# A gain vector loaded as 16 contiguous rows and transposed on TensorE, in a fused mixer, attention and expert layer

## The edit

`ln_mix_g` is loaded as 16 rows of 128 contiguous numbers into a corner of `stage`, which nobody uses yet. That load is now the first on ScalarE's queue, and the one of `ident` the second. TensorE waits for both, transposes the 16x128 block into PSUM bank 3, and then goes on to the row transposes. ScalarE copies the transposed gains into `gains[:, 0, :]`; it does so before the squares of the norm, and waits for the transpose there. ScalarE and VectorE wait for `first_gain`, which that copy raises, where they waited for `first_in`.

```diff
+        gain_rows = stage[0:KT, 0, 0:P]
...
-        first_in, tables_in, mem_in, keys_in, ffg_in = (sem(n) for n in
-            ("first_in", "tables_in", "mem_in", "keys_in", "ffg_in"))
+        ident_in, gain_rows_in, gain_T, first_gain = (sem(n) for n in
+            ("ident_in", "gain_rows_in", "gain_T", "first_gain"))
+        tables_in, mem_in, keys_in, ffg_in = (sem(n) for n in
+            ("tables_in", "mem_in", "keys_in", "ffg_in"))
...
         @block.scalar
         def _(act):
             st = Steps(act, act_step)
-            for dst, src in ((ident[:, :], t_ident), (gains[:, 0, :], ln_mix_g[0].rearrange("(k p) -> p k", p=P))):
-                act.dma_start(dst, src, allow_slow_non_contiguous=True).then_inc(first_in, 16)
+            act.dma_start(gain_rows, ln_mix_g[0].rearrange("(k p) -> k p", p=P)).then_inc(gain_rows_in, 16)
+            act.dma_start(ident[:, :], t_ident).then_inc(ident_in, 16)
...
             act.wait_ge(eps_set, 1)
             load_roots()
+            act.wait_ge(gain_T, 1)
+            nc.scalar.activation(gains[:, 0, :], ps[:, 3, 0:KT], ACT.Copy).then_inc(first_gain, 1)
             norm(0, xin, hh, x_in, (16, 16))
             split_w(0, 2)
-            act.wait_ge(first_in, 2 * 16)
+            act.wait_ge(first_gain, 1)
             store_rowsT_hi(0, 0)
...
             norm(0, xin, hh)
             split_w(0, 2)
-            dve.wait_ge(first_in, 2 * 16)
+            dve.wait_ge(first_gain, 1)
             store_rowsT_lo(0, 0)
...
-            pe.wait_ge(first_in, 2 * 16)
+            pe.wait_ge(gain_rows_in, 16)
+            pe.wait_ge(ident_in, 16)
+            T.transpose(ps[:, 3, 0:KT], gain_rows, ident[0:KT, 0:KT]).then_inc(gain_T, 1)
             transpose_rows(0, hh, 0, KT)
```

## The program it belongs to

```python
def _rms(x, g):
    y = x * lax.rsqrt(jnp.mean(x * x, axis=-1, keepdims=True) + EPS)
    return y * g

def _mixer_block(x, ln_g, w_in, ...):
    h = _rms(x, ln_g)              # ln_g is ln_mix_g, 2048 numbers
    proj = h @ w_in                # 2048 x 11272: forgetting attention, retention, gates
    ...                            # attention, retention, merge
    return x + merged @ w_out

def reference(x, mem, ln_mix_g, ...):
    x = _mixer_block(x, ln_mix_g[l], ...)
    x = _memory_block(x, mem, ...)     # cross-attention into 256 memory tokens
    x = _peer_block(x, ...)            # 8 heads, 16 of 16384 experts each, per token
    return x
```

## Baseline

| | before |
|---|---|
| time, median of 3 runs | 2263.52 us (2262.72 to 2263.53) |
| span of the profiled execution | 2260.1 us |
| PE busy | 1899.0 us (84%) |
| VectorE / ScalarE / GpSimd busy | 1195.1 / 593.7 / 844.9 us |
| DMA traffic | 709.81 MB, mean 314 GB/s |
| chain that ended last, by engine | PE 45%, DMA 40%, DVE 10%, POOL 3%, issue 2%, ACT 1% |
| of it, DMA gains<-in_ln_mix_g | 1% |

### Profiler output for the unedited kernel

How to read it: one execution, slowest core, us unless ns; L and a number is a source line. 1 busy time by engine, 2 the same in 40 slices (tenths; PEclk the granted TensorE clock), 3 DMA queues, 4 the chain that set the end, 5 groups by cost and what they waited for, 6 DMA issues and landing times.

```text
span 2260.1 us, 20335 instructions
## 1 busy us (share of the span) xinstructions
PE 1899.0 (84%) x6492; PEld 1177.5 (52%) x6492; DVE 1195.1 (53%) x1669; ACT 593.7 (26%) x1197; POOL 844.9 (37%) x1043
## 2 busy tenths in 40 slices
PE   6999999999999978973997777777777777777779
PEld 5888778888888867861432222222232222222234
DVE  5565444545656454896567644444444444444440
ACT  5444445555544452011101101010010101001011
POOL 0000000000000000566678785665566565666541
PEclk9999899999999999996999999999999999999999
DMA  7555345555565542979999999999999999999996
GB/s 234 187 186 187 130 149 199 183 186 188 192 232 182 190 138 95 372 298 361 420 420 420 420 421 420 421 420 420 420 421 420 420 420 421 421 420 420 420 421 267
DMA packets 167201, 709.81 MB, mean 314 GB/s; under 512 B 21218, under 2 KB 21730, under 8 KB 100706
## 3 DMA queue, kind: packets, MB, share of 16 engines
q0 software_dynamic: 74944, 542.67, 58.3%
q1 hardware_dynamic: 89986, 166.25, 21.6%
q10 hardware_dynamic: 2208, 0.07, 0.1%
HBM read 706.85 MB, written 2.10 MB: 314 GB/s over the span
## 4 chain that ended last, share of the span: by engine, by line
PE 45%; DMA 40%; DVE 10%; POOL 3%; issue 2%; ACT 1%; POOLq 0%; DVEq 0%; ACTq 0%
DMA expert_rows<-in_peer_u,idx_u 33%; PE ps L1179 33%; PE ps L1420 6%; DMA expert_rows<-in_peer_v,idx_v 5%; DVE expert_rows L1126 5%; PE ps L1393 3%; POOL expert_rows L368 2%; DMA gains<-in_ln_mix_g 1%; PE ps L1212 1%; POOL idx_v L380 1%; PE ps L1201 1%; POOL idx_u L393 0%; PE ps L1228 0%; PE ps L1251 0%; PE ps L1250 0%
## 5 line engine op out<-in xcount | busy, mean ns | idle before, releaser
L1420 PE MATMUL ps<-expert_rows,stage 128*128 128x512 f32 x2048 | 931.8, 602 | 315.3 <-DMA expert_rows<-in_peer_v,idx_v 270.0
L1126 DVE CUSTOM_DVE_ANT_0 expert_rows<-expert_rows,normed 128x2048 f32<-128x2048 f32 x256 | 583.5, 2292 | 570.7 <-DMA expert_rows<-in_peer_u,idx_u 569.2
L1420 PEld LDWEIGHTS ps<-expert_rows,stage 128*128 128x128 f32 x2048 | 373.9, 190 | 873.0 <-issue 822.7
L1179 PE MATMUL ps<-weight_parts,rowsT_parts 128*128 128x512 f32 x3264 | 756.7, 392 | 1.4 <-DVE rowsT_parts L1039 1.4
L1179 PEld LDWEIGHTS ps<-weight_parts,rowsT_parts 128*128 128x128 f32 x3264 | 612.6, 189 | 129.6 <-issue 1.8
L787 DVE TENSOR_TENSOR weight_parts<-weight_ring,weight_parts 128x1024 fp32r<-128x1024 f32 x272 | 331.2, 1225 | 337.6 <-ACT weight_parts L433 336.8
L433 ACT ACTIVATE weight_parts<-weight_ring 128x1024 fp32r<-128x1024 f32 x272 | 286.9, 1060 | 373.9 <-PE ps L1179 371.2
L368 POOL DMA_INDIRECT expert_rows<-in_peer_u,idx_u x256 | 294.7, 1151 | 39.8 <-issue 29.0
L380 POOL COPY idx_v<-expert_idx 128x1 uint32 (+1 forms) x256 | 179.2, 700 | 327.3 <-PE ps L1420 327.0
L368 POOL DMA_INDIRECT expert_rows<-in_peer_v,idx_v x256 | 268.0, 1047 | 48.4 <-DVE acts L1126 24.3
L716 ACT ACTIVATE tri<-acts 128x8 f32 (+1 forms) x32 | 6.7, 208 | 985.9 <-DVE acts L1126 985.9
(11 more groups left out here) (197 smaller groups left out, 746.3 us busy)
## 6 DMA issues: line engine op xcount, KB each, us to landing
weight_ring<-in_w_in SPq DMA_DIRECT2D x88, 1024.0 KB, 4.9
weight_ring<-in_w_out SPq DMA_DIRECT2D x16, 1024.0 KB, 5.0
weight_ring<-in_w_peer_q SPq DMA_DIRECT2D x13, 1024.0 KB, 5.6
weight_ring<-in_w_mkv SPq DMA_DIRECT2D x8, 1024.0 KB, 4.9
weight_ring<-in_w_fox_up SPq DMA_DIRECT2D x8, 1024.0 KB, 5.0
weight_ring<-in_w_ret_up SPq DMA_DIRECT2D x8, 1024.0 KB, 5.0
weight_ring<-in_w_mq SPq DMA_DIRECT2D x4, 1024.0 KB, 5.1
weight_ring<-in_w_mo SPq DMA_DIRECT2D x4, 1024.0 KB, 5.0
```

What stands on the lines that cost most here:

```text
L1126: V.tensor_tensor_reduce(out=urows[k], in0=urows[k], in1=hh[:, tile, :], scale=1.0, scalar=0.0, op0=ALU.mult, op1=ALU.add, accum_out=acts[ ...
L1179: ins = T.matmul(ps[:, 2 * par + t, :], hTs[:, rp, k0 + KU * i + kk, t * P:(t + 1) * P], ws[:, wp, n % NRING, kk, :], start=i == 0 and kk ...
L1420: ins = T.matmul(ps[:, 4 * tile + b, :], diag[k], vrows[k][:, b * CW:(b + 1) * CW], start=False, stop=last and k == NG - 1)
```

## Timing with the edit

Run time stayed within half a per cent, down by 0.19%.

| | before | after |
|---|---|---|
| time, median | 2262.56 us (2256.05 to 2264.54, 22 runs) | 2257.45 us (2252.07 to 2259.67, 22 runs) |
| ratio, 95% interval | 1 | 0.9981 (0.9973 to 0.9989) |
| span of the profiled execution | 2260.1 us | 2251.2 us |
| first row transpose on TensorE | 19.52 us | 15.58 us |
| first projection matmul | 25.45 us | 21.50 us |

By the ratio the kernel is faster by 0.19%, 4.3 us (2.5 to 6.1). The medians differ by 5.1 us and the two profiled spans by 8.9 us. The profiled execution of the kernel after took 2252.96 us, the third lowest of its 22 times, so the difference of the spans overstates the change.

A forecast was written before the change was run, and what follows sets the result against it. The gain gather was taken to bound the first 20 us; 7.3 + 2.33 + 3.85 = 13.5 us for the first row transpose, 6.0 earlier, weight split costing about 0.3, saving about 5.5: 2258.0 us, range 2256.0 to 2260.8.

The forecast's parts named there:

- The start: First 20 us: without the gain gather the first row transpose comes at 13.5 us instead of 19.52; saving about 5.5 us.
- a gain of over 0.2%: Whole kernel: time under 2259.0 us, chance 0.70; within 0.2% had 0.26, slower 0.04.
- The new wait in front of the norm: ScalarE before the norm: identity, gain transpose and copy come first, so the first square starts near 7.3 us instead of 5.90.
- the identity's landing: ScalarE's queue: the identity, issued at 1.20 us, lands 5.3 us after issue, at about 6.5 us.
- Transpose and copy: Before the first square: gain transpose and its copy add an estimated 0.8 us after the identity's landing.
- From the first square to the first row transpose: Norm: second square follows 2.33 us later, then 3.85 us to the normalised rows; first row transpose at 13.5 us.
- VectorE's weight split behind the norm: Behind the norm: the first weights' split, 2.36 us, formerly inside the old wait, now costs about 0.3 us.
- The saving reaches the end whole: Behind the first matmul: everything starts relative to it, so about 5.5 us should arrive at the end.
- The strongest way to the other side: Start: identity lands as late as 13 us, delaying norm and weight split; time near 2264.5 us; slower had chance 0.04.

## Afterwards

### Why the prediction was right in its time and wrong in one size

The prediction said 2258.0 us, 5.5 us less; measured were 2257.45 us and 4.3 us less by the ratio (2.5 to 6.1). That the time came out within 0.6 us is in part luck. The start, where the saving was said to arise, gave 3.95 us and not 5.5, which alone would have led from the 2263.52 us of the prediction's three runs to 2259.6. Another 1.0 us came from the median of the kernel before, which was 2262.56 in 22 runs, and 1.2 us is the part of the difference of the medians for which the start does not account. The prediction also gave 0.70 to a gain of over 0.2%, and the measured 0.19% (0.11 to 0.27) lies on that border.

**The main cause.** The gather of 2048 single gain numbers landed 18.3 us after its issue, and both the transposes and their stores stood behind it while the normalised rows were ready at 12.34 us. After the change nobody waits for such a gather, the first projection matmul starts at 21.50 us instead of 25.45, and those 3.95 us reach the end. Three experiments bear on this. With the gather left in beside the new loads and no engine waiting for it, the first projection matmul came at 21.30 us, so the traffic was not the cost. With the gather kept and only the transposes freed from it, that matmul came at 24.73 us and the time did not change measurably (ratio to before 0.9995, 0.9984 to 1.0007), so freeing the transposes alone moved the start by 0.7 us, because the stores still waited for the gains. And with two extra squares that put the first projection matmul back to 25.0 us, the time was that of before within its interval (ratio 0.9998, 0.9988 to 1.0008).

The size of that gather is in the packets, here in the DMA rows of the kernel before (packets, MB, share; then KB and us to landing):

```profile
q10 hardware_dynamic: 2208, 0.07, 3.9%
...
gains<-in_ln_mix_g ACTq DMA_DIRECT2D x1, 8.0 KB, 18.3
```

ScalarE's queue moved 2208 packets before and 176 after, 2032 fewer, which is 2048 numbers less 16 rows. The Trainium skill, page "DMA: Bandwidth & Descriptors", section "Rules for kernel authors", says of a non-contiguous last dimension that it "Lowers to one descriptor per element"; the trace agrees.

**The new wait in front of the norm: right in kind, too small in size.** The prediction put ScalarE's first square behind the identity, the gain transpose and a copy, at 7.3 us instead of 5.90. It came at 9.46. The mis-sized term is the identity's landing: the prediction took over the 5.3 us that the trace of before shows for it, though the change moved the place of its issue. Issued 0.45 us later, behind the gain rows and level with the second tile of x, the identity took 7.8 us and landed at 8.95, not 6.5. With the two loads issued in the other order it took 5.3 us again, the gain rows landed at 6.55, and the first projection matmul came at 19.49 us, 2.0 us earlier. With the gain copy moved behind the norm instead, the first square started at 5.67 us and that matmul came at 18.21. So the placing of the wait costs 3.3 us at the first matmul, of which 2.1 us reach the forget-gate matmuls, because TensorE then stalls for weights that ScalarE splits only after the small tables have landed at 27.5 us. These 2.1 us are read from the traces. The times do not resolve them: with the other order of the loads the kernel was 6.6 us faster than before (4.1 to 8.8), with the copy behind the norm 4.7 (2.3 to 7.2), and with the change as it is 4.3 (2.5 to 6.1).

**Transpose and copy.** Estimated at 0.8 us; from the landing at 8.95 to the square at 9.46 it was 0.5.

**From the first square to the first row transpose.** 2.33 + 3.85 = 6.18 us were forecast, 15.58 - 9.46 = 6.12 measured.

**VectorE's weight split behind the norm.** The forecast was that this split would lie right behind the norm and cost 0.3 us, a figure given without a source. It did come onto the chain, but cost nothing: it ended at 17.7 us, just when the first stored rows were there for VectorE (17.76), and from the first row transpose to the first projection matmul both kernels take 5.9 us. The prediction's own sum, 6.0 less 0.3, is 5.7 us; the 0.2 us to the forecast 5.5 have no term.

**The saving reaches the end whole.** It does, by the two long stretches. From the first projection matmul to the forget-gate matmuls the kernels take 197.6 and 197.7 us, and from the first expert matmul to the end 1208.6 and 1208.8.

**The strongest way to the other side** was an identity that lands at 13 us and holds back the norm until the gain is gone. It landed later than assumed, by 2.4 us, and not by 6.5.

**What stays open.** The two profiled spans differ by 8.9 us, and 4.7 us of that are not from the start. TensorE's clock fell a second time in the trace of before, which makes 3.0 us. Its first fall was shorter in the trace of after, which makes 1.7 us, and there the trace of after is the shortest of the eight, six of which took 47.0 or 47.1 us. The second fall stands in three of eight profiled executions, all three with the first projection matmul at 25.0 us or later: both executions of the kernel before, and that of the kernel after with the two extra squares. The five with that matmul at 24.7 or earlier lack it. With one or two executions each and only 0.3 us between the groups this can be chance or an effect of the timing. If the late start brought it in every execution, the change would gain 3.95 + 3.0, about 7 us, which is above the interval of the ratio (6.1 at most).

The bare times speak for a spread that all kernels have: before ranges over 8.5 us and after over 7.6. Their lowest times, 2256.05 and 2252.07 us, differ by 4.0, the size of the start alone, and their highest, 2264.54 and 2259.67, by 4.9. The spread goes with the clock: of 35 further runs of the kernel before, the seven with a mean granted clock of 0.983 took 2256.06 to 2260.94 us, and the four with 0.980 or less 2262.93 to 2264.65. The intervals are too wide to tell 4.0 from 5.1.

### What to carry to other kernels

A load of single numbers across partitions can be the latest thing at the start of a kernel, though it is 8 KB: look for the engine whose first wait it ends, and load rows and transpose where TensorE is idle anyway. When a load changes its place in the issue order, its landing time has to be estimated anew and not taken from the old trace; put the load that others wait for first. Place a new wait behind the work that doesn't need it: here the copy stood before squares that could have run 3.8 us earlier.

### What the runs showed of the hardware that was not expected

A 64 KB load issued second on its queue, at 1.20 us, took 7.4 to 7.8 us to land, and issued first, at 0.75, it took 5.3 or 5.4, in four profiled executions against four. The gain rows of 8 KB took 3.0 to 3.5 us as the first load of that queue and 5.3 as the second. No run separates the place on the queue from the 0.45 us. In the execution where both are seen, the second 1 MB tile of x was there at 8.38 us and the identity at about 8.6, in the one before the change the first tile at 5.90 and the identity at about 6.05: the identity landed near the tile that was issued level with it. The Trainium skill, page "DMA: Bandwidth & Descriptors", section "Queues, rings and completion order", says that each DMA engine takes turns between queues packet by packet; by that rule small loads share with the large ones rather than wait for all of them, and no run here separates the two.

2048 more packets of 4 bytes over the first 20 us cost the path of the start nothing: in the kernel after, the first square stood at 9.31 us with them and at 9.46 without, both behind the identity. Where the first square waited for x itself, it started at 5.90 us with them (the kernel before) and at 5.67 without (the gain copy behind the norm). They were not free for the rest of the traffic. From 5 to 18 us the DMA moved 363 GB/s with them and 393 without, and the last of the small tables released ScalarE at 28.52 us instead of 27.61.

TensorE's clock fell in the forget-gate matmuls, 16 and 8 columns wide, in the kernels before and after. In front of the first logits TensorE stood idle for 1.13 us in both kernels. In the kernel before the clock fell a second time, about 2 us after TensorE had gone back to work (0.66 in the ten microseconds from 270 us), and in the kernel after it stayed at 1.00, so this idle time alone does not decide it.
